# Routed experts in twenty rounds of three, from two alternating sets of three buffers

### Which function is being tuned?

```python
def swiglu(x, w_gate, w_up, w_down):
    return (jax.nn.silu(x @ w_gate) * (x @ w_up)) @ w_down
...
def moe_ffn(h, lw):
    ...
    _, eidx = lax.top_k(sel, TOP_K)
    gates = jnp.take_along_axis(scores, eidx, axis=-1)
    gates = gates / jnp.sum(gates, axis=-1, keepdims=True) * ROUTED_SCALE
    routed = moe_dispatch(x, eidx, gates, lw['exp_w_gate'], lw['exp_w_up'], lw['exp_w_down'])
    shared = swiglu(x, lw['sh_w_gate'], lw['sh_w_up'], lw['sh_w_down'])
    return (routed + shared).reshape(B, L, D)
```

### What was edited?

After the two fixed rounds, each of the 20 rounds takes three experts: one of the 20 largest with 64 slots, and two with 32 slots. In the steady part, the even rounds use one set of three buffers and the odd rounds the other. The first six of these rounds are written out, since the shared expert's buffers come free only during them; their buffers follow a table. The last round alone loads gates and ups in halves. The table of order and of slots has four columns per round, two of which belong to the expert with 64 slots, so 84 columns in place of 64. The next layer's first three weight loads wait for the round before the last, and the fourth for the last.

```diff
-TURNS = 10
-QUAD_CAP, PAIR_CAP = 32, 64
-ROUNDS = 2 + 2 * TURNS
+TRIOS = 20
+BIG, SMALL = 64, 32
+ROUNDS = 2 + TRIOS
+COLS = FIXED + 4 * TRIOS
+UP_AT, DOWN_AT = 2, 4
+UNROLLED = 6
...
+        BUFFERS = ((D_, A, B), (C_, F, A), (B, D_, F), (A, C_, F), (B, D_, A), (C_, F, S_))
+        def buffers(r):
+            return BUFFERS[r] if r < UNROLLED else ((A, B, D_), (C_, F, S_))[r % 2]
...
-                        sp.wait_ge(S["up_done"], ROUNDS * l - 1)
+                        sp.wait_ge(S["up_done"], ROUNDS * l - (1 if n - starts[l] < 3 else 0))
...
+                sp.wait_ge(S["up_done"], r0 + 3)
+                load_to(1, (A,), x1[2:])
+                load_to(2, (B,), x2[:1])
+                load_half(D_, l, x2[1], 0, "even_in")
+                load_fourth_up(l, x2[1], "even_in")
+                sp.wait_ge(S["down_done"], r0 + 3)
+                load_dn_to(1, (A,), x1[2:])
+                load_dn_to(2, (B, D_), x2[:2])
...
+                sp.wait_ge(S["up_done"], r0 + 6)
+                load_to(4, (A,), x4[2:])
+                load_to(5, (C_, F, S_), x5)
+                sp.wait_ge(S["down_done"], r0 + 6)
+                load_dn_to(4, (A,), x4[2:])
+                load_dn_to(5, (C_, F), x5[:2])
+                sp.wait_ge(S["sh_down"], l + 1)
+                load_dn_to(5, (S_,), x5[2:])
+                def trio_loads(m, r, at, last=False):
+                    js = buffers(r)
+                    x = [expert_in(sp, l, at(trio_at(r) + n)) for n in TAKES]
+                    sp.wait_ge(S["up_done"], m * 2 + (r0 + r + 1))
                     if last:
+                        for half in range(2):
+                            load_halves_to(r, js, x, half)
                     else:
+                        load_to(r, js, x)
+                    sp.wait_ge(S["down_done"], m * 2 + (r0 + r + 1))
+                    load_dn_to(r, js, x)
+                with sp.Fori(0, (TRIOS - UNROLLED) // 2 - 1) as m:
+                    for r in (UNROLLED, UNROLLED + 1):
+                        trio_loads(m, r, lambda x: bass.ds(m * 8 + x, 1))
+                for r in (TRIOS - 2, TRIOS - 1):
+                    trio_loads(0, r, lambda x: slice(x, x + 1), last=(r == TRIOS - 1))
...
-                    b, w = u % 2, P // len(gus)
+                    b = u % 2
+                    places = ((0, 64), (64, 64)) if len(gus) == 2 else ((0, BIG), (BIG, SMALL), (BIG + SMALL, SMALL))
...
-                            for h, weights in enumerate(gus):
-                                ins = mmul(PS[w * h:w * h + w, 5, FF * half:FF * half + FF], xg[:, k, w * h:w * h + w],
+                            for (at, w), weights in zip(places, gus):
+                                ins = mmul(PS[at:at + w, 5, FF * half:FF * half + FF], xg[:, k, at:at + w],
```

More of the change, by code:

```diff
@@ L55, with trio_at @@
 FIXED = 4
-TURNS = 10
-QUAD_CAP, PAIR_CAP = 32, 64
-ROUNDS = 2 + 2 * TURNS
-PER_TURN = 6
-UP_TURN, DOWN_TURN = 1, 2
-ARENA = 18816
+TRIOS = 20
+BIG, SMALL = 64, 32
+ROUNDS = 2 + TRIOS
+COLS = FIXED + 4 * TRIOS
+TAKES = (0, 2, 3)
+UP_AT, DOWN_AT = 2, 4
+UNROLLED = 6
+ARENA = 18560
 TAKEN, NEVER = 3.0e38, -3.0e38
[L67 to L72, removed]
+def trio_at(r):
+    return FIXED + 4 * r
 CONSTS = ["ident", "ones", "cols", "rot_d", "cos_d", "sin_d", "fwd", "bwd", "before", "iota",
-          "order"]
+          "first", "iota_trio", "rank"]
 EARLY = 3
@@ L146, in shape_constants @@
     a[:, AT["cols"], 13] = first
[L147 to L154, removed]
+    cap, rank = np.full(COLS, BIG), np.arange(COLS)
+    for r in range(TRIOS):
+        at = trio_at(r)
+        cap[at + 1], cap[at + 2:at + 4] = 10 ** 6, SMALL
+        rank[at:at + 2] = FIXED + r
+        rank[at + 2:at + 4] = FIXED + TRIOS + 2 * r + np.arange(2)
+    a[:, AT["cols"], 16:16 + COLS] = cap
+    a[:, AT["first"], 0:E], a[:, AT["rank"], 0:COLS] = first[:E], rank
+    a[:, AT["iota_trio"]] = np.concatenate([np.arange(BIG), np.arange(SMALL), np.arange(SMALL)]) + 1
     return a[:, :EARLY].reshape(P, -1), a[:, EARLY:].reshape(P, -1)
@@ L252, in trunk @@
         flag_i = sb("flag_i", [1, DEPTH], I32)
-        order_i = sb("order_i", [1, DEPTH, E], I32)
+        order_i = sb("order_i", [1, DEPTH, COLS], I32)
         at = [0]
@@ L330, in trunk @@
         score = carve(G * E).rearrange("p (g e) -> p g e", g=G)
[L331 to L336, removed]
+        chosen_of, left_of = carve(G * E + G * 64), carve(3 * G * 8 + G * E)
+        selv = chosen_of[:, 0:G * E].rearrange("p (g e) -> p g e", g=G)
+        gtop = chosen_of[:, G * E:].rearrange("p (g a b) -> p g a b", g=G, a=GROUPS)
+        gsc, top8, gleft = (left_of[:, 16 * n:16 * n + 16].rearrange("p (g a) -> p g a", g=G) for n in range(3))
+        eleft = left_of[:, 48:].rearrange("p (g e) -> p g e", g=G)
+        pos, wgt = (x[:, 0:G * COLS].rearrange("p (e g) -> p e g", g=G) for x in (chosen_of, left_of))
         hit = carve(1024)
@@ L346, in trunk @@
         y_gained = xn.rearrange("p c t -> p (c t)")[:, 0:D]
-        key_row, above, chosen = (hit[0:E, E * n:E * n + E] for n in range(3))
-        key_col, rank = hit[0:E, 3 * E:3 * E + 1], hit[0:E, 3 * E + 1:3 * E + 2]
-        counts = hit[0:E, 3 * E + 2:3 * E + 4]
+        key_row, above = (hit[0:E, E * n:E * n + E] for n in range(2))
+        chosen = hit[0:E, 2 * E:2 * E + COLS]
+        key_col, rank = hit[0:E, 240:241], hit[0:E, 241:242]
+        counts = hit[0:E, 242:244]
         turned_in = hit[0:E, 512:1024].rearrange("p (a t) -> p a t", a=4)
-        pos = carve(G * E).rearrange("p (e g) -> p e g", g=G)
-        wgt = carve(G * E).rearrange("p (e g) -> p e g", g=G)
         over_gated = carve(G * P).rearrange("p (g s) -> p g s", g=G)
@@ L408, in trunk @@
             gate_done up_done down_done sh_down order_ready sh_dn_in fixed_dn_in last_fixed_in
-            quad_in quad_up_in quad_dn_in pair_in pair_up_in pair_dn_in
+            even_in even_up_in even_dn_in odd_in odd_up_in odd_dn_in
             cond_ready caches_placed
@@ L444, in trunk @@
                 if n - starts[l] < RING:
-                    slot = n if l == 0 else expert_slot[l - 1][(1 + n - starts[l]) % RING]
+                    slot = n if l == 0 else expert_slot[l - 1][(0, 1, 3, 2)[n - starts[l]]]
                 else:
@@ L570, in trunk @@
         GATHERED, UPPED, TURNED, DOWNED, PE_STEPS = BEFORE + 1, BEFORE + 3, BEFORE + 4, BEFORE + 5, 6
+        A, B, C_, D_, F, S_ = range(6)
+        BUFFERS = ((D_, A, B), (C_, F, A), (B, D_, F), (A, C_, F), (B, D_, A), (C_, F, S_))
+        def buffers(r):
+            return BUFFERS[r] if r < UNROLLED else ((A, B, D_), (C_, F, S_))[r % 2]
         def expert_in(sp, l, at):
@@ L582, in over_loads @@
                 sp.wait_ge(S["down_done"], ROUNDS * (l + 1) - 1)
-                with sp.Fori(0, E) as e:
+                with sp.Fori(0, COLS) as e:
                     sp.wait_ge(o["pe"], e * (PE_STEPS * OW) + BEFORE)
@@ L591, in over_loads @@
                                  ).then_inc(o["w"], 16)
-                sp.wait_ge(o["pe"], E * PE_STEPS * OW + BEFORE)
+                sp.wait_ge(o["pe"], COLS * PE_STEPS * OW + BEFORE)
         block = ctx.enter_context(nc.Block())
@@ L704, in _ @@
                 sp.wait_ge(S["order_ready"], l + 1)
-                x3 = expert_in(sp, l, slice(quad_at(0) + 3, quad_at(0) + 4))
-                load_fourth_up(l, x3, "quad_up_in")
-                load_dn(3, l, x3, "quad_dn_in")
-                sp.wait_ge(S["sh_gate"], l + 1)
-                load_half(3, l, x3, 0, "quad_in")
-                xf = expert_in(sp, l, slice(pair_at(0), pair_at(0) + 1))
-                xs = [expert_in(sp, l, slice(quad_at(0) + j, quad_at(0) + j + 1)) for j in range(3)] + [x3]
@@ L714, in _ @@
[L714 to L717, removed]
-                sp.wait_ge(S["down_done"], r0 + 1)
[L719 to L723, removed]
@@ L724, in _, with experts @@
-                load_half(2, l, xs[2], 1, "quad_up_in")
-                load(RING, l, xf, "pair_in")
-                sp.wait_ge(S["down_done"], r0 + 2)
[L727 to L741, removed]
+                def experts(r, *which):
+                    at = trio_at(r)
+                    return [expert_in(sp, l, slice(at + TAKES[n], at + TAKES[n] + 1)) for n in which]
@@ new lines, in load_to, with load_halves_to, load_dn_to @@
+                def load_to(r, js, x, last=False):
+                    told = ("even_in", "odd_in")[r % 2]
+                    for j, xj in zip(js, x):
+                        load(j, l, xj, told)
+                def load_halves_to(r, js, x, half):
+                    told = (("even_in", "even_up_in"), ("odd_in", "odd_up_in"))[r % 2][half]
+                    for j, xj in zip(js, x):
+                        load_half(j, l, xj, half, told)
+                def load_dn_to(r, js, x):
+                    told = ("even_dn_in", "odd_dn_in")[r % 2]
+                    for j, xj in zip(js, x):
+                        load_dn(j, l, xj, told)
@@ new lines, in _ @@
```

(171 more changed lines are left out.)

### What does the profiler show before the change?

One profiled execution on the slowest core, in us unless ns is written; L12 is line 12 of the kernel. 1 busy time (PEld: TensorE's weight loads), 2 busy tenths in 40 slices (PEclk: granted clock), 3 DMA queues, 4 the chain that ended last, 5 costly groups with the idle time before them and its releaser, 6 DMA issues.

```text
span 1325.4 us, 22620 instructions
## 1 busy us (share of the span) xinstructions
PE 1220.9 (92%) x9596; PEld 834.4 (63%) x9596; DVE 280.4 (21%) x720; ACT 239.4 (18%) x533; POOL 2.8 (0%) x13
## 2 busy tenths in 40 slices
PE   6999999998998898889999999999899898889896
PEld 4566687666765465546565658766667565556564
DVE  1252362110011010111034425401010110011012
ACT  2363132110010110011034421411010110011002
POOL 0000000000000000000000000000000000000000
PEclk9999999999999898889999999999999998889899
DMA  9879849999999999999966663999999999999993
GB/s 386 335 316 350 340 184 420 404 423 413 428 424 426 424 428 427 426 424 424 419 229 257 246 235 144 422 415 424 427 408 423 423 430 424 427 424 429 423 420 135
DMA packets 65684, 496.60 MB, mean 375 GB/s; under 512 B 8912, under 2 KB 11216, under 8 KB 23120
## 3 DMA queue, kind: packets, MB, share of 16 engines
q1 hardware_dynamic: 61552, 493.62, 90.0%
q10 hardware_dynamic: 4064, 2.00, 0.5%
HBM read 493.60 MB, written 2.00 MB: 374 GB/s over the span
## 4 chain that ended last, share of the span: by engine, by line
PE 54%; DMA 36%; SPq 3%; DVE 3%; issue 2%; ACT 1%; DVEq 0%; ACTq 0%
DMA gu<-in_exp_w_both 35%; PE PS L2231 17%; PE PS L1735 7%; PE PS L2067 4%; PE PS L2158 4%; PE PS L2267 4%; PE PS L2165 3%; PE PS L1677 2%; PE PS L1645 1%; DMA gu<-in_w_in 1%; PE PS L2116 1%; SPq L624 1%; SPq L627 1%; PE PS L1858 1%; PE PS L1869 1%
## 5 line engine op out<-in xcount | busy, mean ns | idle before, releaser
L2231 PE MATMUL PS<-gu,arena 128*32 128x256 f32 (+1 forms) x2848 | 237.5, 416 | 65.0 <-DMA gu<-in_exp_w_both 65.0
L2231 PEld LDWEIGHTS PS<-gu,arena 128*32 128x32 f32 (+1 forms) x2848 | 131.7, 124 | 158.8 <-DMA gu<-in_exp_w_both 72.3
L2158 PE MATMUL PS<-arena 128*128 128x128 f32 x1408 | 176.3, 278 | 0.5 <-ACT arena L1067 0.5
L2158 PEld LDWEIGHTS PS<-arena 128*128 128x128 f32 x1408 | 164.0, 192 | 17.8 <-issue 16.7
L2231 PE MATMUL PS<-arena 128*64 128x256 f32 x704 | 159.9, 386 | 8.9 <-DMA gu<-in_exp_w_both 8.9
L2165 PE MATMUL PS<-arena 128*128 128x256 f32 x704 | 160.2, 380 | 1.4 <-ACT arena L1050 1.4
L2267 PE MATMUL PS<-dn,arena 128*32 128x512 f32 (+1 forms) x688 | 160.2, 596 | 0.0
L2267 PE MATMUL PS<-arena 128*64 128x512 f32 (+1 forms) x336 | 152.6, 597 | 2.3 <-DVE arena L1550 1.6
L2165 PEld LDWEIGHTS PS<-arena 128*128 128x128 f32 x704 | 130.2, 190 | 20.5 <-ACT arena L1050 3.2
L2231 PEld LDWEIGHTS PS<-arena 128*64 128x64 f32 x704 | 96.0, 139 | 67.8 <-issue 19.0
L1556 DVE TENSOR_TENSOR arena<-arena,PS 128x256 f32<-128x256 f32 x44 | 18.5, 421 | 554.6 <-ACT arena L1063 554.6
(11 more groups left out here) (264 smaller groups left out, 1023.8 us busy)
## 6 DMA issues: line engine op xcount, KB each, us to landing
gu<-in_exp_w_both SPq DMA_DIRECT2D x72, 2048.0 KB, 20.6
dn<-in_exp_w_down SPq DMA_DIRECT2D x86, 1024.0 KB, 26.2
arena<-in_exp_w_down SPq DMA_DIRECT2D x42, 1024.0 KB, 27.0
gu<-in_w_ada SPq DMA_DIRECT2D x20, 2048.0 KB, 9.1
arena<-in_exp_w_both SPq DMA_DIRECT2D x20, 2048.0 KB, 23.5
gu<-in_exp_w_both SPq DMA_DIRECT2D x34, 1024.0 KB, 19.4
xh<-in_exp_w_both SPq DMA_DIRECT2D x12, 2048.0 KB, 36.1
gu<-in_w_in SPq DMA_DIRECT2D x8, 2048.0 KB, 14.9
```

The lines of the kernel that those rows point to most:

```text
L2158: ins = mmul(PS[:, 4, (c % 4) * P:(c % 4) * P + P], h_tok[:, g, c], onehot[b][:, g], start=(g == 0), stop=(g == 1))
L2231: ins = mmul(PS[w * h:w * h + w, 5, FF * half:FF * half + FF], xg[:, k, w * h:w * h + w], weights[half][:, k], start=(k == 0), stop=(k == ...
```

### How long did it take before?

| What | Value |
|---|---|
| Time, median of 3 runs | 1327.57 us (1327.25 to 1329.88) |
| Profiled execution: its time, its span | 1327.29 us, 1325.4 us |
| Busy share of the span: PE, PEld, DVE, ACT | 92%, 63%, 21%, 18% |
| HBM read | 493.60 MB, 374 GB/s over the span |
| Chain that ended last | PE 54%, DMA 36% |
| Largest item of that chain | DMA gu<-in_exp_w_both, 35% of the span |
| Issue to landing, gate and up of 2048 KB into gu | 20.6 us median, x72 |
| Issue to landing, down of 1024 KB into dn | 26.2 us median, x86 |

### What was predicted before the run?

Bound by the weight stream, steady part unchanged; at each layer's end 5 us gained less 1.8 to 3.5 us, net 1.5 to 3.2 us, 3 to 6.4 us for two, taken as 4.5 us: 1323.1 us, range 1318.5 to 1328 us.

### Did it help?

New time over old: 1.3888, so slower.

The changed kernel takes 1844.41 us (median of 4 runs, 1842.28 to 1845.75) against 1328.55 us for the kernel before. The ratio is 1.3888, with a 95% interval of 1.3865 to 1.3911. It is slower by 39%, or 516 us.

The account below looks back on a forecast made before the run.

Parts of the forecast that it names:

- the inference from quads and pairs to trios: Gate and up block: 7.04 us with four experts, 7.08 us with two, so 7.1 us with three.
- bound by its weight stream: Expert stage, steady turn: six experts, 18.9 MB at 426 GB/s, take the whole 44.3 us; the change should cost the same.
- A thin spot in the stream: Shared expert's down matmuls: buffer releases come before the stream is empty, with only some 3 us to spare.
- a dry queue there: Queue blocked behind the shared expert's down matmuls, dry about 4 us per layer, giving about 1331 us; slower had chance 0.13.
- the last landing before the tail would come 5 us earlier: End of the stream: 12 loads of 1024 KB follow the landing instead of 10, so it comes 5 us earlier.
- the block behind it would take back 1.8 to 3.5 us: Trio before the last, not loaded in halves: whole gate and up block, 7.1 to 8.9 us, behind the landing.
- the 1.5 us that was the low end: End of each layer: low end of the net gain of 1.5 to 3.2 us.

### Why was the prediction wrong?

The prediction gave 1323.1 us, with 1318.5 to 1328 us as its range, and 0.13 for slower. The kernel took 1844.41 us.

**The step that failed** was the inference from quads and pairs to trios: the gate and up block took 7.04 us with four experts side by side and 7.08 us with two, "so a round of three should take 7.1 us too". It took 18.1 us. What quads and pairs had in common was not the number of tiles but that all tiles of a round had one width, 32 or 64 columns. A trio has 64, 32 and 32. On the chip the 64-column tile shared TensorE with neither of the others, and each change of width cost 0.13 us more.

**The main cause, shown.** The 516 us come from the mix of widths in a round: the 64-column tile and the two of 32 columns took TensorE one after the other, so that a gate and up block took 18.1 us in place of 7.0 us. With the 64-slot expert split into two 32-column tiles of the same weights, and all else as changed, the kernel took 1337.1 us and the block 6.95 us. With three tiles of 32 columns (half of the large expert's slots left out) it took 1329.68 us, so it isn't the number three. With mixed widths put into the pairs of the kernel before, and nothing else, that kernel went from 1328 to 1541.23 us. With the mixed widths grouped, so that the width changes 3 times in a block and not 31 times, the changed kernel took 1671.21 us.

**The sum.** A trio's gate and up block lost 18.11 - 7.04 = 11.1 us, its down block 7.94 - 3.57 = 4.4 us. The round went from 18.3 to 33.7 us of TensorE, past the 22.2 us in which the loads of three experts arrive (half of the 44.3 us that a turn of six took before). In the first layer, from the start of the first round after the fixed ones to the end of the last down block, it was 668.75 - 241.76 = 427.0 us before and 928.58 - 243.08 = 685.5 us after. The difference of 258.5 us, twice, is 517 us, for a measured 516 us. The line of the kernel before at which its stretch ends:

```profile
665.07 3.68 PE PS L2267 x16
```

**What bounds the kernel.** The statement that the stage is bound by its weight stream was right of the kernel before (426 GB/s, DMA share 1.01) and of the change with four equal tiles (the same two numbers); it was wrong of the change, whose stream fell to 278 GB/s because it waited for TensorE.

**The start.** A thin spot in the stream was expected at the shared expert's down matmuls, and a dry queue there was named as the strongest way to slower, at 1331 us. The queue did run dry, and much earlier: at 250 to 260 us it moved 15 GB/s, inside the first trio's slow block. Its dryness was a consequence and not the cause. With four equal tiles in the place of three, the dry queue did not come: the thinnest 20 us of the stream between 260 and 400 us held 400 GB/s, at the shared expert's down matmuls, and in the kernel before 403 GB/s.

**The end.** It was predicted that the last landing before the tail would come 5 us earlier, and that the block behind it would take back 1.8 to 3.5 us. The change as made hides this; with four equal tiles the first layer's landing came at 631.4 us in place of 636.2 us, and the block behind it took 8.8 us in place of 5.28 us. That block ended at 640.35 us, 1.2 us ahead of the block before, a little under the 1.5 us that was the low end. The gain was then lost: TensorE stood 4.4 us before the last round, and the gates after it took 5.1 to 5.35 us in place of 3.60 us, at a granted clock of 0.71 and 0.68 in place of 1.00. The prediction had no term for that pause. A transfer of kind "instruction" ran inside it in both layers, but no run tested whether TensorE waited for that, and the cause is open.

### What carries over to other kernels?

In these runs, matmuls side by side in column groups of TensorE were priced by the widths in the mix, not by their number: before tiles are regrouped, look for a stretch of the trace in which that very mix runs. Where a round needs 64 slots for one operand and 32 for others, split the wide one into two tiles of 32 with the same weights; in this case that took the kernel from 1844 to 1337 us. If widths must differ, group the matmuls by width, which saves the changes but not the lost overlap.

### What did the runs show of the hardware?

Tiles of one width overlap in twos, threes and fours: 64, 96 or 128 instructions on 256 columns took 6.9 to 7.1 us at a granted clock of 1.00. Behind a wait for weights, a block of four tiles took 8.8 us, at 0.81. With 64, 32 and 32 columns in turn, 96 such instructions took 18.1 us; grouped by width they took 14.35 us. The narrow tiles still ran beside each other, 0.01 us apart.

A change of width cost 0.134 us in the gate and up block and 0.135 us in the down block. The Trainium skill, TensorEngine Tiling (Array Packing), Key Properties, says: "Changing tiling mode (not just tile) drains the TensorE". The traces agree: in a mixed round the narrow tiles start 0.57 us after the wide one and never beside it, and each change of width costs 0.13 us. That three tiles of 32 columns gain from running together stands in the Trainium skill, TensorE: Matmul & The Clock Gate, Measured speedup vs the span model; the run with three such tiles agrees, at 6.94 us for a block in which they start within 0.04 us of each other.

The profile hides such a loss from a reader of busy shares: from 300 to 900 us PE showed 100% busy and a granted clock of 1.00, while it started only 511 matmuls from 500 to 600 us, where the kernel before had started 812 in the same stretch of its own span. The count in a window, or the length of a block beside its count, tells it.
